# Order of work on VectorE and ScalarE changed at six waits of a hybrid encoder block

## The chip, the cores and the metric

The kernel runs as one program on all 8 cores of one Trainium2 chip. Every core computes 128 of the 1024 output rows and there is no exchange between cores. The metric is the device time of the slowest core, in microseconds (us). Cores 0 to 3 are one die, 4 to 7 the other. The time before is 360.66 us, the median of three runs (360.37 to 361.54).

## The reference, cut to what matters

One layer of an encoder with two token mixers. All numbers are float32.

```python
h = layer_norm(concat(meta, x), ln_emb_g, ln_emb_b)          # 16 meta tokens + 1024 tokens, 1024 wide
a_q, a_f, a_i, a_g, b_q, b_k, b_v, g_a, g_b = split(h @ w_in)
f = lb + (1 - lb) * sigmoid(a_f);  k = 1 - f;  v = a_i;  q = silu(a_q)
o = hgrn2_mix(q, k, v, log(f))          # per 64-token chunk: decayed attention inside, state across chunks
out_a = rms_norm(o) * a_norm_g * silu(a_g)
out_b = sliding_window_attention(rope(b_q), rope(b_k), b_v, sink)   # window 128, 8 query, 2 key heads
gates = sigmoid(concat(g_a, g_b) + b_gate)
merged = gates[:D] * (out_a @ w_proj_a) + gates[D:] * (out_b @ w_proj_b)
h = layer_norm(ALPHA * h + merged @ w_o, ln1_g, ln1_b)
ff = square(relu(h @ w_up)) @ w_down                          # 1024 -> 4096 -> 1024
return layer_norm(ALPHA * h + ff, ln2_g, ln2_b)[meta:]
```

## The kernel before, in words

**Split products.** Every large product is made of three matmuls in the format fp32r: each operand is written as a high part and a low part, and high*high, low*high and high*low are added in PSUM. The weights are read in *granules* of 512 KB, 128 partitions by 1024 numbers, 118 in all. For each granule the SyncE queue issues a DMA into `w_raw`; ScalarE copies it to `w_hi` (line 819, called by `w_high(upto)`, which handles all granules below `upto` not yet done); VectorE subtracts, `w_lo = w_raw - w_hi` (line 1083, called by `w_low(upto)` in the same way, called a *split* here; "split 17" is that of granule 17). There are 12 slots, used in a ring of 4 up to the last gate and as 12 after. A slot is refilled once TensorE has finished with its granule. Activations are split likewise: `hT_hi` by ScalarE, `hT_lo` by VectorE.

**Units.** TensorE works through a list of *units*, one per product of 512 columns (24 matmuls for 1024 rows of weight, 12 for 512 rows): `own_f, own_i, q, ext_f, ext_i, f0, own_kv, ext_kv, i0, bq, f1, g, i1, f2, i2, ...` for the input projection, with `f_j`, `i_j` for the tiles of earlier tokens; then `gate0` to `gate3`, `pb0`, `pb1` (attention branch), `pa0`, `pa1` (recurrence branch), `wo00, wo10, wo01, wo11` (output projection), and `up` and `down` of the feed-forward stage. Unit number u writes PSUM bank u % 2, so it waits until the result of unit u - 2 has been read: function `bank_free` waits for ScalarE's copy (`act_took`), and behind unit `g` also for VectorE's first product into `gg` (`dve_gg`, line 1314). So `bq` waits for the copies of `ext_kv`, and `f2` for `g`.

**Order.** Nothing is scheduled at run time. Each engine runs its own hand-written list in order, and waits on semaphores; an instruction that waits holds everything behind it on its engine.

The places of the change, in order of time:

- ScalarE near 66 to 73 us: `X` holds exponents of decays of six levels and one more; GpSimd makes them (lines 1558 to 1563), ScalarE takes the exponential of each (line 933), VectorE multiplies them (lines 1251 to 1256). Behind the seven exponentials stand the copies of `ext_kv` (`keys_and_values(1, ...)`: ktm, vmeta, vwin) and `w_high(18)`, then `values(1)` and `hT_high(3)`. TensorE does `i0`, the transposes of tile 3, `bq` (granules 14 to 17), decay sums, then `f1`, which needs `hT_lo` of tile 3.
- VectorE near 101 to 108 us: three copies into `Afull`, `stats_x(5)`, `norm_x(5)`, `decayed_keys(2)` (line 1158, waits for ScalarE's exponential `decays(2)`), a product of `QE` with `decay` (line 1310), two products into `gg` (1314, 1317). TensorE does `i1`, running sums, `keys_values(2)` (needs `eD` of line 1158 and ScalarE's copy `vv` of `i1`), then `f2`.
- Near 203 to 216 us: `gate(n)` on VectorE adds the bias into `gates` (line 1366), on ScalarE takes the sigmoid (line 1008). The squares of the recurrence output (line 1017) go to GpSimd, which makes `orms` in two small operations (lines 1538, 1539), and VectorE makes `o_gated` of it (line 1406). TensorE transposes `o_gated` after the first granule of `pb1`. `pb1` may start when VectorE's add of gate 3 has freed its bank.
- 216 to 239 us: `gated_attention(n)` makes `mb` (line 1400), `merged(n)` makes `ma` (lines 1419, 1421), `merged_low(kg)` makes `mT_lo` (line 1425). TensorE transposes `ma` of half 0 after the first granule of `pa1` and of half 1 behind `wo00`. Granules 38 to 41 belong to `pb`, 42 to 45 to `pa`, 46 to 53 to `wo`, 54 to 57 to `up0`.
- 239 to 254 us: `residual_stats` adds the residual half by half (line 1448), quarter by quarter for the last unit (1460), with the statistics (1443, 1463). In the first norm one split is put between the two halves. The norm follows in three pieces (columns 0 to 255, 256 to 511, 512 to 1023); `h1_low(piece)` makes `hT_lo` of each (line 1476). `up0` uses granule 54 with piece 0, 55 with piece 1, 56 and 57 with piece 2.

Of the kernel before, what the change touches and what calls it, by code (L numbers as in the profile page):

```python
# [134 lines left out]
def build(nc, x_own, x_ext, x_prior, ln_emb_g, ln_emb_b, weights, b_gate, lb_logits, a_norm_g, sink, ln1_g, ln1_b,  # L135
# [678 lines left out]
    def _(act):  # L814
# [116 lines left out]
        for n in range(NL + 1):  # L931
            act.wait_ge(pool_dec, min(2 * n + 2, 2 * NL + 1))
            fn(X[:, n, :], X[:, n, :], ACT.Exp).then_inc(act_E, 1)
        keys_and_values(1, "ext_kv")
        w_high(18)
# [70 lines left out]
        def gate(n):  # L1006
            act.wait_ge(dve_gate, n + 1)
            fn(gates[:, n, :], gates[:, n, :], ACT.Sigmoid).then_inc(act_gate, 1)
# [4 lines left out]
        gate(2)  # L1013

# [47 lines left out]
    def _(dve):  # L1062
# [183 lines left out]
        for n, h in enumerate(LEVELS):  # L1246
            dve.wait_ge(act_E, n + 1)
            parts = [z.rearrange("p (q h) -> p q h", h=2 * h) for z in (X[:, n, :], pin[:, 1, :], pin[:, 0, :])]
            left = [z[:, :, 0:h] for z in parts]
            right = [z[:, :, h:2 * h] for z in parts]  # L1250
            mark(V.tensor_tensor(left[0], left[0], left[1], ALU.mult))  # L1251
            mark(V.tensor_tensor(right[0], right[0], right[2], ALU.mult))  # L1252
# [4 lines left out]
        w_low(18)  # L1257
# [45 lines left out]
        V.tensor_copy(Afull[CHUNK:P, :, 1, :], Amat[CHUNK:P, :, :]).then_inc(dve_A, 1)  # L1303
        stats_x(5)
        norm_x(5)
        decayed_keys(2)
# [87 lines left out]
        w_low(44)  # L1394
        gate(3)

# [12 lines left out]
        gated_attention(0)  # L1409
        dve.wait_ge(act_oaT, 1)  # L1410
        V.tensor_tensor(oaT_lo[:, :, :].rearrange("p h n -> p (h n)"), ps[:, 7, :],
                        oaT_hi[:, :, :].rearrange("p h n -> p (h n)").bitcast(F32), ALU.subtract).then_inc(dve_oaT, 1)
        w_low(46)
        gated_attention(1)
        w_low(49)
# [13 lines left out]
        merged(0)  # L1429
        w_low(50)  # L1430
        merged_low(0)
        merged(1)
        w_low(51)
# [3 lines left out]
        def residual_stats(n, out, quarters, before, first, second, between=lambda: None):  # L1437
# [7 lines left out]
            for half, unit in ((1, before), (0, first)):  # L1445
                unit_done(dve, unit)
                hs = slice(HALF * half, HALF * (half + 1))
                mark(V.scalar_tensor_tensor(out[:, hs], res[:, hs], ALPHA, ps[:, 2 + half, :], ALU.mult, ALU.add))
                if half == 1:
                    between()  # L1450
# [31 lines left out]
        n1 = PRIOR + 2  # L1482
        residual_stats(n1, res, 1, "wo10", "wo01", "wo11", lambda: w_low(56))
        dve.wait_ge(ln1_in, 32)
        for piece, hs in enumerate(PIECES):
# [9 lines left out]
            if piece > 0:  # L1495
                h1_low(piece - 1)
        h1_low(2)
# [156 lines left out]
```

## Time and profile before

| | before |
|---|---|
| median of 3 runs | 360.66 us (360.37 to 361.54) |
| profiled execution, its own time | 360.52 us |
| span of its slowest core (core 0), first to last instruction | 358.5 us |
| spans of the 8 cores | 353.1 to 358.5 us |
| mean granted TensorE clock of the cores | 0.909 to 0.928 |
| TensorE matmuls busy | 327.7 us, 91% of the span |
| VectorE busy | 273.1 us, 76% |
| of it the 118 splits | 137.9 us |
| ScalarE busy | 209.6 us, 58% |
| DMA | 73.75 MB, 206 GB/s on average |

The profile shows one execution. Busy time of TensorE is modelled from its pipelined matmuls, so 91% does not say that it runs at its peak: the granted clock, a share of full speed, says how fast. Times of events below are us from the start of the span of core 0. In the name of a group, `ps<-w_hi,hT_hi` is what is written and from what.

### The profile page before, as it was taken

What the parts mean: (1) busy time and instruction counts of PE and PEld (TensorE: products, weight loads), DVE (VectorE), ACT (ScalarE), POOL (GpSimd) and SP (SyncE); (2) the same over time, 40 slices, a digit from 0 to 9 for tenths busy, and PEclk for the clock granted to TensorE, in tenths of its full rate; (3) what the DMA queues carried; (4) which work ended last, traced back from release to release, by engine and by line L of the source; (5) the groups of instructions that cost most, each with busy time, mean ns of one, the idle gap of its engine ahead of it and who ended that gap; (6) DMA issues with size and microseconds to landing.
All of it is one profiled execution on the core that took longest, in us unless ns stands there. A gap on an engine that the chain in (4) does not pass through costs nothing.

```text
span 358.5 us, 4384 instructions; the slowest of 8 cores (353.1 to 358.5 us)
## 1 busy us (share of the span) xinstructions
PE 327.7 (91%) x1649; PEld 265.5 (74%) x1649; DVE 273.1 (76%) x366; ACT 209.6 (58%) x279; POOL 31.5 (9%) x44
## 2 busy tenths in 40 slices
PE   2698999989979999999999979798999999999991
PEld 2486558768868787878788867586788888888881
DVE  1789679998981858885617897786897778769675
ACT  1465766646740567546517978270869659757730
POOL 1010007900010001000000050001000000000001
PEclk9788999989998999999999987897988889889897
DMA  7998640735326100044999996786699999999901
GB/s 164 357 341 245 209 125 3 205 117 177 87 94 177 59 0 2 0 118 102 316 297 321 316 303 204 202 265 198 191 299 325 324 338 319 324 346 340 346 14 59
DMA packets 22628, 73.75 MB, mean 206 GB/s; under 512 B 4048, under 2 KB 4432, under 8 KB 22480
## 3 DMA queue, kind: packets, MB, share of 16 engines
q1 hardware_dynamic: 22608, 73.48, 65.7%
q8 instruction: 13, 0.21, 0.3%
q14 instruction: 7, 0.06, 0.1%
HBM read 72.39 MB, written 1.05 MB: 205 GB/s over the span
## 4 chain that ended last, share of the span: by engine, by line
PE 59%; DVE 24%; DMA 5%; ACT 4%; issue 3%; SPq 2%; POOL 1%; POOLq 0%; DVEq 0%; ACTq 0%
PE ps L454 55%; DVE w_lo L1083 8%; DMA w_raw<-in_weights 5%; PE ps L540 2%; ACT w_hi L819 2%; DVE xb L1096 1%; SPq L378 1%; DVE hT_lo L1120 1%; DVE stats L1089 1%; PE ps L534 1%; DVE log_lo L1150 1%; DVE X L1252 1%; DVE X L1251 1%; POOL rstd L1539 1%; DVE eD L1158 1%
## 5 line engine op out<-in xcount | busy, mean ns | idle before, releaser
L1083 DVE TENSOR_TENSOR w_lo<-w_raw,w_hi 128x1024 fp32r<-128x1024 f32 x118 | 137.9, 1224 | 6.0 <-ACT w_hi L819 5.9
L819 ACT ACTIVATE w_hi<-w_raw 128x1024 fp32r<-128x1024 f32 x118 | 116.5, 1051 | 25.1 <-DMA w_raw<-in_weights 24.9
L454 PE MATMUL ps<-w_hi,hT_hi 128*128 128x512 f32 (+2 forms) x280 | 114.8, 410 | 5.8 <-DVE w_lo L1083 2.3
L454 PE MATMUL ps<-w_lo,hT_hi 128*128 128x512 f32 (+2 forms) x280 | 112.3, 401 | 0.0
L454 PE MATMUL ps<-w_hi,hT_lo 128*128 128x512 f32 (+2 forms) x280 | 112.0, 400 | 0.0
L454 PEld LDWEIGHTS ps<-w_hi,hT_hi 128*128 128x128 f32 (+1 forms) x280 | 54.2, 194 | 21.9 <-issue 7.1
L454 PEld LDWEIGHTS ps<-w_hi,hT_lo 128*128 128x128 f32 (+1 forms) x280 | 54.2, 194 | 13.0 <-issue 0.3
L454 PEld LDWEIGHTS ps<-w_lo,hT_hi 128*128 128x128 f32 (+1 forms) x280 | 53.9, 193 | 11.5 <-issue 0.3
L454 PE MATMUL ps<-w_hi,uT_hi 128*128 128x512 f32 (+1 forms) x68 | 28.1, 413 | 0.0
L454 PE MATMUL ps<-w_lo,uT_hi 128*128 128x512 f32 (+1 forms) x68 | 27.3, 402 | 0.0
L454 PE MATMUL ps<-w_hi,uT_lo 128*128 128x512 f32 (+1 forms) x68 | 27.3, 402 | 0.0
L1538 POOL TENSOR_SCALAR rstd<-mv 128x1 f32<-128x1 f32 x11 | 4.7, 424 | 230.2 <-DVE mv L1463 136.4
L819 ACT ACTIVATE hT_hi<-ps 128x1024 fp32r<-128x1024 f32 (+2 forms) x13 | 10.7, 826 | 17.8 <-PE ps L762 10.8
L1130 DVE TENSOR_TENSOR sg<-sg,omlrow 128x512 f32<-128x512 f32 (+1 forms) x8 | 5.5, 685 | 17.7 <-ACT sg L849 17.7
L849 ACT ACTIVATE sg<-ps 128x512 f32<-128x512 f32 (+1 forms) x8 | 4.7, 594 | 21.5 <-PE ps L454 21.5
L1039 ACT ACTIVATE ur<-ps 128x512 f32<-128x512 f32 x8 | 4.8, 598 | 20.6 <-PE ps L454 20.6
L1501 DVE TENSOR_TENSOR uT_lo<-ps,uT_hi 128x512 fp32r<-128x512 f32 x8 | 5.5, 690 | 14.3 <-ACT uT_hi L819 14.3
L454 PEld LDWEIGHTS ps<-w_hi,uT_lo 128*128 128x128 f32 x68 | 14.0, 206 | 2.6
L454 PEld LDWEIGHTS ps<-w_hi,uT_hi 128*128 128x128 f32 x68 | 14.1, 207 | 2.3
L454 PEld LDWEIGHTS ps<-w_lo,uT_hi 128*128 128x128 f32 x68 | 14.1, 207 | 2.3
L1096 DVE SCALAR_TENSOR_TENSOR xb<-xb,mv,lng 128x1024 f32<-128x1024 f32 x8 | 10.7, 1344 | 4.7 <-POOL rstd L1539 4.7
L1120 DVE TENSOR_TENSOR hT_lo<-ps,hT_hi 128x1024 fp32r<-128x1024 f32 x8 | 9.7, 1218 | 4.4 <-ACT hT_hi L819 4.3
(215 smaller groups left out, 404.5 us busy)
## 6 DMA issues: line engine op xcount, KB each, us to landing
w_raw<-in_weights SPq DMA_DIRECT2D x118, 512.0 KB, 6.8
xb<-in_x_prior SPq DMA_DIRECT2D x7, 512.0 KB, 7.5
gates<-in_b_gate SPq DMA_DIRECT2D x1, 1024.0 KB, 6.3
lng<-in_ln_g SPq DMA_DIRECT2D x2, 512.0 KB, 8.7
lnb<-in_ln_b SPq DMA_DIRECT2D x2, 512.0 KB, 9.8
xb<-in_x_own SPq DMA_DIRECT2D x2, 256.0 KB, 3.7
lng<-in_ln_emb_g SPq DMA_DIRECT2D x1, 512.0 KB, 8.1
lnb<-in_ln_emb_b SPq DMA_DIRECT2D x1, 512.0 KB, 8.9
```

Of the source, the lines that this page charges most:

```text
L378: sp.dma_start(w_raw[:, slot_of(g), :], weights[g]).then_inc(w_landed[slot_of(g)], 16)
L454: return nc.tensor.matmul(o, lhsT, rhs, start=start, stop=stop, skip_group_check=True)
L540: last = nc.tensor.transpose(ps[0:rows, bank, P * h:P * (h + 1)], src(h), ident[:, :])
L819: return fn(dst, src, ACT.Copy)
L849: fn(sg[0:rows, :], ps[0:rows, U[name] % 2, :], ACT.Sigmoid).then_inc(act_unit, 1)
L1039: fn(ur[:, b % 2, :], ps[:, b % 2, :], ACT.Relu).then_inc(act_ur, 1)
L1083: V.tensor_tensor(w_lo[:, s, :], w_raw[:, s, :], w_hi[:, s, :].bitcast(F32), ALU.subtract).then_inc(dve_wlo, 1)
L1096: link(V.scalar_tensor_tensor(tile, tile, mv[:, i % 2, 0:1], g, ALU.subtract, ALU.mult))
L1120: V.tensor_tensor(hT_lo[:, s, :, :].rearrange("p k n -> p (k n)"), ps[:, 2:4, :].rearrange("p b n -> p (b n)"), hT_hi[:, s, :, :].rearrang ...
L1130: link(V.tensor_tensor(sg[0:rows, :], sg[0:rows, :], omlrow[0:rows, :], ALU.mult))
L1501: V.tensor_tensor(uT_lo[:, b % 2, :, :].rearrange("p k n -> p (k n)"), ps[:, 6 + b % 2, :], uT_hi[:, b % 2, :, :].rearrange("p k n -> p (k ...
L1538: link(G.tensor_scalar(dst, src, scale, eps, ALU.mult, ALU.add))
```

## The change

It moves calls and changes arguments of `w_low` and `w_high`; no computation is added or left out. The indices of the splits are moved as follows: split 17 between two levels; 38, 39 before gate 3 and 40, 41 behind it; 42 to 53 one or two at a time between the steps of the branches; 55 from between the residual's halves to behind the third scale.

```diff
@@ ScalarE @@
         for n in range(NL + 1):
+            if n == 3:
+                keys_and_values(1, "ext_kv")
+            elif n == 5:
+                w_high(18)
             act.wait_ge(pool_dec, min(2 * n + 2, 2 * NL + 1))
             fn(X[:, n, :], X[:, n, :], ACT.Exp).then_inc(act_E, 1)
-        keys_and_values(1, "ext_kv")
-        w_high(18)
         values(1)
...
         gate(2)
+        w_high(43)
         act.wait_ge(pe_o, 1)
@@ VectorE @@
         for n, h in enumerate(LEVELS):
+            if n == 4:
+                w_low(18)
             dve.wait_ge(act_E, n + 1)
...
         V.tensor_tensor(QE[:, :], QE[:, :], pin[:, 0, :], ALU.mult).then_inc(dve_X, 1)
-        w_low(18)
         meta_state()
...
+        decayed_keys(2)
         stats_x(5)
         norm_x(5)
-        decayed_keys(2)
...
         gate(2)
-        w_low(44)
+        w_low(40)
         gate(3)
+        w_low(42)
...
         gated_attention(0)
+        w_low(43)
...
-        w_low(46)
+        w_low(44)
         gated_attention(1)
-        w_low(49)
+        w_low(45)
...
         merged(0)
+        w_low(46)
+        merged_low(0)
+        w_low(48)
+        merged(1)
         w_low(50)
-        merged_low(0)
-        merged(1)
-        w_low(51)
         merged_low(1)
         w_low(55)
...
-        residual_stats(n1, res, 1, "wo10", "wo01", "wo11", lambda: w_low(56))
+        residual_stats(n1, res, 1, "wo10", "wo01", "wo11")
...
             if piece > 0:
                 h1_low(piece - 1)
+        w_low(57)
         h1_low(2)
```

## Rows read from the trace of the kernel before

**Rows 1.** Waits of TensorE: us in total, times, longest.

```profile
PE ps L540 <- DVE ma L1421: 2.6, 1, 2.6
...
PE ps L454 <- DVE gates L1366: 2.2, 1, 2.2
PE ps L454 <- ACT vwin L819: 2.0, 1, 2.0
PE ps L454 <- DVE eD L1158: 2.0, 1, 2.0
```

**Rows 2.** Windows: stretch; busy PE, PEld, DVE, ACT, POOL; PEclk, DMA share, GB/s.

```profile
108.27:111.68 3.41, 3.41 (x9) 2.64 (x8) 0.27 (x1) 0.00 (x0) 0.00 (x0) 0.50 0.98 238
...
261.97:277.08 15.11, 15.11 (x64) 12.57 (x63) 12.89 (x13) 11.42 (x16) 0.00 (x0) 0.81 1.01 323
253.95:351.00 97.05, 96.76 (x416) 80.69 (x416) 78.38 (x76) 66.78 (x80) 0.00 (x0) 0.88 0.88 287
```

**Rows 3.** Timelines of ScalarE, VectorE, TensorE, 66 to 87: start, us, what.

```profile
66.22 2.70 ACT L933 ACTIVATE X<-X 128x512 f32<-128x512 f32 x5
...
72.67 0.27 ACT L819 ACTIVATE vwin<-ps 64x128 f32<-64x128 f32 x1
...
76.45 1.21 DVE L1083 TENSOR_TENSOR w_lo<-w_raw,w_hi 128x1024 fp32r<-128x1024 f32 x1
...
78.18 1.21 DVE L1120 TENSOR_TENSOR hT_lo<-ps,hT_hi 128x1024 fp32r<-128x1024 f32 x1
...
80.80 0.39 PE L454 MATMUL ps<-w_hi,hT_hi 128*128 128x512 f32 x1
...
86.24 0.39 PE L454 MATMUL ps<-log_hi,upto_r 128*128 128x512 f32 x1
```

**Rows 4.** Timelines of ScalarE, VectorE, TensorE, 100 to 109.

```profile
100.49 0.60 ACT L878 ACTIVATE eD<-ps 128x512 f32<-128x512 f32 x1
104.53 0.60 ACT L819 ACTIVATE vv<-ps 128x512 f32<-128x512 f32 x1 [3.44 <-PE ps L454]
...
100.92 1.42 DVE L1089 BATCH_NORM_STATS2 stats<-xb 128x6 f32<-128x512 f32 x2
...
106.06 0.75 DVE L1158 SCALAR_TENSOR_TENSOR eD<-kk,valid,eD 128x512 f32<-128x512 f32 x1
...
107.06 0.68 DVE L1314 TENSOR_TENSOR gg<-gg,ps 128x512 f32<-128x512 f32 x1
...
108.00 0.53 PE L454 MATMUL ps<-w_hi,hT_hi 128*128 128x512 f32 x1
```

**Rows 5.** One window, one group of the page, and timelines, 206 to 219.

```profile
208.60:239.20 30.60, 25.86 (x102) 20.36 (x101) 24.72 (x31) 19.80 (x29) 4.79 (x2) 0.82 0.77 232
...
L1538 POOL TENSOR_SCALAR rstd<-mv 128x1 f32<-128x1 f32 x11 | 4.7, 424 | 230.2 <-DVE mv L1463 136.4
...
206.32 6.89 DVE L1083 TENSOR_TENSOR w_lo<-w_raw,w_hi 128x1024 fp32r<-128x1024 f32 x6
...
218.21 0.69 DVE L1411 TENSOR_TENSOR oaT_lo<-ps,oaT_hi 128x512 fp32r<-128x512 f32 x1 [2.09 <-ACT oaT_hi L819]
...
209.49 3.78 POOL L1538 TENSOR_SCALAR orms<-osum 128x4 f32<-128x4 f32 x1 [55.00 <-ACT o_squares L1017]
...
209.43 0.43 PE L454 MATMUL ps<-w_lo,obT_hi 128*128 128x512 f32 x1
...
211.26 0.43 PE L454 MATMUL ps<-w_hi,obT_lo 128*128 128x512 f32 x1
```

**Rows 6.** Timelines of VectorE and TensorE, 239 to 267.

```profile
239.76 1.22 DVE L1083 TENSOR_TENSOR w_lo<-w_raw,w_hi 128x1024 fp32r<-128x1024 f32 x1
...
251.98 0.69 DVE L1476 TENSOR_TENSOR hT_lo<-ps,hT_hi 128x512 fp32r<-128x512 f32 x1 [2.65 <-ACT hT_hi L819]
252.59 13.70 DVE L1083 TENSOR_TENSOR w_lo<-w_raw,w_hi 128x1024 fp32r<-128x1024 f32 x12
...
253.95 0.52 PE L454 MATMUL ps<-w_hi,hT_hi 128*128 128x512 f32 x1 [0.89 <-DVE w_lo L1083]
```

More of the change, by code:

```diff
@@ L1429, in _, with residual_stats @@
         merged(0)
+        w_low(46)
+        merged_low(0)
+        w_low(48)
+        merged(1)
         w_low(50)
-        merged_low(0)
-        merged(1)
-        w_low(51)
         merged_low(1)
         w_low(55)
-        def residual_stats(n, out, quarters, before, first, second, between=lambda: None):
+        def residual_stats(n, out, quarters, before, first, second):
             quarter = HALF // 2
@@ L1448, in residual_stats @@
                 mark(V.scalar_tensor_tensor(out[:, hs], res[:, hs], ALPHA, ps[:, 2 + half, :], ALU.mult, ALU.add))
-                if half == 1:
-                    between()
             settle()
```

## The prediction

> **What bounds the kernel now.** I read the waits of TensorE first, since TensorE has little idle time and the end of the run is a stage of dense matmuls. Four of its waits lie where the diff works: 2.0 us for ScalarE's copy of the second key/value unit, 2.0 us for VectorE's decayed keys, 2.2 us for the last gate, 2.6 us for the merge of the branches [rows 1]. A fifth, 0.89 us for a split behind the residual norm, stands on a matmul [rows 6]. Next I read the clock: the granted clock was 0.50 (the 1.2 GHz level) for 3.41 us right after the decayed-key wait, and in the feed-forward stage it averaged 0.88, with stretches of 0.81 such as the one of 15.11 us [rows 2]. A lost microsecond of idle can therefore be worth more than itself, or less. Then I read both sides of each wait: what the releasing engine does before it, and which *other* condition of the same waiting matmul comes true last. That decides this case.
>
> Units of cost: a split on VectorE (w_lo) is 1.14 us (12 in 13.70 us) [rows 6]; a VectorE instruction of 512 columns lasts 0.68 us by its row [rows 4], and since the rows of a chain overlap by some 0.08 (13.70 us for twelve splits against 12 x 1.22) I take 0.6 for one of a chain; a matmul of 512 columns starts every 0.227 us at full clock ((86.24 - 80.80)/24) [rows 3] and every 0.261 us at 0.81 ((211.26 - 209.43)/7) [rows 5].
>
> **Part 1, key/value copies and split 17.** ScalarE ran five exponentials without a break (66.22 to 68.92); the three copies came only at 72.25 to 72.94, behind two more exponentials that wait for GpSimd [rows 3]. Ahead of the fourth they end near 68.5. So the unit bq starts when TensorE's transposes end, near 71.0, not behind the last copy at 73.2. Split 17, which bq needs after 18 matmuls (71.0 + 18 x 0.227 = 75.1), moves from 76.45-77.6 [rows 3] to behind four of six levels: the levels after it and two products of 512 columns fill the 2.5 us between, so it ends near 75.1. bq with its decay sums then ends near 77.0 in place of 80.8. But the next unit, f1, needs VectorE's hT_lo of its tile, which ends at 79.4 [rows 3]; VectorE has the same instructions before it in either order. The wait of 2.0 us comes back as one of 2.4 us behind VectorE. f1 starts at 79.45, not 80.80; if the clock is at half after this idle, 3.4 us of it cost 1.6, and f1 ends at 86.5 against 86.24. The 1.3 us that may be left end at the next VectorE results (the normed tile, and the products that release the cross term), since VectorE is the chain to 107.7. Value: 0; bounds -0.3 (gain) to +0.5.
>
> **Part 2, decayed keys.** They move ahead of statistics and norm of tile 5, from 106.06 to the first moment that both VectorE (free at 100.92) and ScalarE's exponential (100.49 + 0.60 = 101.09) allow: 101.1 to 101.9 [rows 4]. keys_values(2) then waits for ScalarE's copy vv, which ends at 105.13, so it runs at 105.2 instead of 106.86: 1.6 us earlier. The step after it, the unit f2, needs its PSUM bank, and that is released by VectorE's first product into gg, 107.06 to 107.74; f2 started at 108.00 [rows 4]. That product stands behind everything that moved. VectorE waits 0.2 us for the exponential (nothing is queued that could run meanwhile) and does the same work: gg ends at 107.96, f2 starts at 108.2. The idle of 2 us lies behind keys_values(2) instead of ahead of it, and the half clock [rows 2] is likely to follow as before. Value: +0.2; bounds -0.3 to +0.5. From here to the last gate everything runs relative to TensorE and shifts along.
>
> **Part 3, last gate to merge.** All times in the frame of before. VectorE's chain from 208.6 (two of the six splits from 206.32 done [rows 5]) to 239.2 is 24.72 us busy and so 5.9 idle [rows 5], and it contains the same instructions in both orders. So only its idle counts:
> - gate 3 add 208.6-209.2 (its unit is complete at 208.5: the first matmul at 0.81 is near), two splits to 211.5. TensorE's pb1 follows pb0 (last start 211.26) at once; before it waited for the add at 213.1.
> - ScalarE puts one more w_hi (about 1.0 us) ahead of the squares, which before ended when GpSimd began, 209.49: now 210.5. GpSimd's two orms operations took 3.78 and about 1.0 us [rows 5]. The first ended at 213.27, when the run of splits ended (206.32 + 6.89 = 213.21). The same operation for rstd takes 0.42 on average [rows 5]. I take it that the splits hold it: it ends when VectorE goes idle at 211.5, the second by 212.4. Bounds for orms: 211.3 and 215.4 (its full 4.8 us again). VectorE idle 0.9.
> - o_gated (1.1) to 213.5, mb to 214.1, split 42 to 215.2, oaT_lo to 215.9. Transposes of o_gated sit between the two granules of pb1 (213.1; 213.6 to 214.0), ScalarE's copy is ready at 214.9, so VectorE has no idle there (before, 2.09 us [rows 5]). pa0 starts at 216.0 against 219.0.
> - split 43, mb, split 44 to 218.8. pa0 has 12 matmuls, 3.1 us, complete at 219.4: idle 0.6. Merge 0 (two instructions) to 220.8. Before, it stood behind three splits until 226.5.
> - split 45 to 221.9 (TensorE waits 0.4 for it), mT copy at 222.3: idle 0.4; mT_lo to 223.0; splits 46, 47 to 225.2; merge 1 to 226.6; splits 48, 49; mT_lo 229.5; five splits to 235.3.
>
> Idle 1.9 in place of 5.9: split 54 ends 4.0 us earlier (235.3 against 239.2). TensorE meets waits of 0.3 to 0.5 for splits 45, 46, 48 but no 2-us one, and the output projection ends near 236.5; its second half is wanted at 238.0.
>
> The Trainium skill, page "SBUF — State Buffer", section "Who interferes with whom", says that a VectorE instruction with two SBUF inputs contends with a GpSimd one that reads SBUF, the later one blocked until the other is through. One split would hold orms only to about 209.9 by this; the row shows a whole run of them. By either, orms is out by 211.6 in the new order, and the sum is the same.
>
> **Part 4, residual norm.** Split 55 (1.14 us, at 239.76, between the two residual adds [rows 6]) leaves the chain: the norm is reached 4.0 + 1.1 = 5.1 us earlier. It returns with split 56 behind the third scale, ahead of h1_low(2). There VectorE idled 2.65 us for ScalarE before [rows 6], which covers the 2.3 of the two splits. So granule 56, before at 253.95 after a wait of 0.89 and about 1.0 lost, now follows granule 55: another 1.0. Bounds 0 to 1.2: without the cover (pieces ready sooner than the two splits) h1_low(2) is late by up to 0.7.
>
> **Sum.** From the profiled execution (360.52; its span 358.5, 2.0 around it; the median 360.66 is 0.04% away): +0.2 - 4.0 - 1.1 - 1.0 = -5.9, so 354.6. The feed-forward stage (97.05 us at 0.88 [rows 2]) is TensorE's and only moves. Before, about 30 us of 0.81 fell on the stretch 209 to 254, where waits hid them in part; with that stretch six us shorter a little more falls on dense matmuls: 3 us at 0.261 for 0.227 cost 0.4. Forecast **355.0**.
>
> **Rivals.**
> 1. *orms takes its time by itself.* For: the row of 3.78. Against: the 0.42 mean. o_gated starts 3.0 later than above; 358.0.
> 2. *The second wait and its half clock really go.* If f2 followed keys_values(2) at once: 1.6 and 1.6 us more, 351.8. Against: f2's bank is free only after gg; the start 108.00 fits it.
> 3. *Transfers.* Slots free earlier only as fast as TensorE frees them; with DMA at 0.77 in this stretch and 1.01 later [rows 2, 5] a late granule could take half the gain: 358. Against: ScalarE and VectorE run granules behind the landings.
> 4. *A permanent 0.81.* Mechanism: fewer idles keep the load up, so 0.81 no longer alternates with 1.0. At 0.88 some 63% of the stage was at 0.81 (0.12/0.19), 61 us; the other 36 us at 0.261/0.227 cost 5.4: 360.0. By the clock alone, 97.05 x 0.88/0.81 = 105.4, it is 8.4 and 363.0. Against: rows show the stretch ended after 15.11 us though TensorE was busy all through [rows 2]. The Trainium skill, "TensorE: Matmul & The Clock Gate", section "Seeing it yourself", has a limiter of 13/16 that holds while several cores of a die run dense matmuls; the trace shows its value but not the holding.
> 5. *Slower: half clock between gate and norm.* Many small waits in place of two large ones, each followed by 0.50. Place: 211.5 to 236. At half clock 72 matmuls x 0.45, 24 of half width x 0.23 and transposes of 2 us need 40: the projection ends at 251, nine later than before, 369. It decides when TensorE loses over 7.6 us there (1.5 of slack, 6.1 of gain), that is with half clock on 15 of the 25 us. Against: in the rows half clock follows only idles of 2 us.
>
> **Chances and range.** Forecast 0.72; rival 1 0.08; 2 0.04; 3 0.04; 4 0.07 (0.05 of it within 0.3%, 0.02 slower); 5 0.04; no effect at all 0.01. Under 0.3% (1.1 us) a change can't be told from none. Faster 0.88, same 0.06, slower 0.06. The lower bounds of parts 1, 2 and 4 together give 353.7 and the clock may add or take a microsecond, so the range goes from 352.3, near rival 2, up to 358.3, which takes in rivals 1 and 3; rival 2 and most of 4 and 5 are left out, some 0.15.
>
> **What would show it.** Part 1: the wait on ScalarE's vwin gone, a new one of about 2.4 us on hT_lo near 77, f1 ending near 86. Part 2: eD near 101, keys_values(2) near 105, f2 no earlier than 108. Part 3: waits on gates and ma gone, orms' first operation ending with the second split, split 54 four us earlier, VectorE idle below 2.5 us. Part 4: no wait before granule 56; feed-forward stage still 97 us. Wrong if f2 starts before 107, if orms takes 4.8 us again, or if that stage's mean clock falls below 0.85.

## The result, and the profile after

The change runs in 356.94 us (median of ten runs, 356.07 to 365.46) against 360.83 for the kernel before (median of ten beside them, 360.06 to 363.88). The ratio is 0.988 with a 95% interval of 0.9847 to 0.9913 (runs that a lowered clock on part of the cores disturbed are left out of the ratios, as far as they can be told apart, which leaves two of six runs for part 3 alone and three of nine for part 4 alone further down). Forecast were 355.0 us and a range of 352.3 to 358.3. So the sign and the range held. Of the 5.7 us expected, 1.8 did not come by the medians and 1.3 by the ratio. The profiled execution took 356.10 us, against 360.52 before; its slowest core is core 2.

First the waits of TensorE on core 2 of the changed kernel (us in total, times, longest):

```profile
PE ps L454 <- DVE w_lo L1086: 3.0, 5, 1.3
PE ps L454 <- issue: 2.2, 1, 2.2
PE ps L454 <- DVE gg L1318: 1.8, 1, 1.8
PE ps L454 <- DVE hT_lo L1114: 1.7, 1, 1.7
PE ps L454 <- DVE hT_lo L1481: 0.7, 1, 0.7
PE ps L762 <- DVE res L1475: 0.6, 1, 0.6
PE ps L454 <- ACT vv L819: 0.4, 1, 0.4
PE ps L540 <- DVE o_gated L1411: 0.4, 1, 0.4
```

All four waits of [rows 1] are gone: `ma`, `gates`, `vwin` and `eD`. In their place stand one on `gg` (1.8), one put down to "issue" (2.2), and small ones behind splits (`w_lo`, five times, 3.0 together). A list of waits alone would have promised more than the 4.4 us that the profiled execution shows; two of the four waits only changed their names.

The place of the "issue" wait is the start of unit f1. Timeline of TensorE, changed kernel, core 2 (start, us, what, idle before):

```profile
79.19 0.39 PE L454 MATMUL ps<-log_lo,after_r 128*128 128x512 f32 x1
81.76 0.47 PE L454 MATMUL ps<-w_hi,hT_hi 128*128 128x512 f32 x1 [2.19 <-issue]
...
107.98 1.13 PE L454 MATMUL ps<-vv,eD 128*128 128x128 f32 x8 [0.39 <-ACT vv L819]
110.91 0.77 PE L454 MATMUL ps<-w_hi,hT_hi 128*128 128x512 f32 x1 [1.80 <-DVE gg L1318]
```

And of VectorE, the same core:

```profile
79.86 0.68 DVE L1166 COPY S<-ps 128x512 f32<-128x512 f32 x1
80.45 1.21 DVE L1123 TENSOR_TENSOR hT_lo<-ps,hT_hi 128x1024 fp32r<-128x1024 f32 x1
...
103.83 0.75 DVE L1161 SCALAR_TENSOR_TENSOR eD<-kk,valid,eD 128x512 f32<-128x512 f32 x1 [0.69 <-ACT eD L878]
...
109.63 0.42 DVE L1314 TENSOR_TENSOR QE<-QE,decay 128x256 f32<-128x256 f32 x1
109.97 0.68 DVE L1318 TENSOR_TENSOR gg<-gg,ps 128x512 f32<-128x512 f32 x1
```

The tile `hT_lo` ends at 81.66 and the matmul starts at 81.76: the wait called "issue" is the one on VectorE that part 1 forecast. Further down, `eD` is ready at 104.58 and the keys times values follow ScalarE's copy at 107.98, but the next unit starts at 110.91, right behind the product into `gg` (109.97 + 0.68 = 110.65).

The third part shows in GpSimd's two operations and what follows. GpSimd of the changed kernel, core 0:

```profile
211.37 1.25 POOL L1544 TENSOR_SCALAR orms<-osum 128x4 f32<-128x4 f32 x1 [57.52 <-ACT o_squares L1020]
212.71 1.02 POOL L1545 TENSOR_TENSOR orms<-orms,neghalf 128x4 f32<-128x4 f32 x1
```

VectorE of the same core:

```profile
209.61 0.69 DVE L1370 TENSOR_TENSOR gates<-ps,gates 128x512 f32<-128x512 f32 x1
210.22 2.35 DVE L1086 TENSOR_TENSOR w_lo<-w_raw,w_hi 128x1024 fp32r<-128x1024 f32 x2
213.76 1.13 DVE L1411 SCALAR_TENSOR_TENSOR o_gated<-ps,orms,gg 128x128 f32<-128x128 f32 x4 [1.19 <-POOL orms L1545]
...
220.76 0.69 DVE L1425 TENSOR_TENSOR ma<-ps,gates 128x512 f32<-128x512 f32 x1 [0.68 <-PE ps L454]
...
230.72 5.76 DVE L1086 TENSOR_TENSOR w_lo<-w_raw,w_hi 128x1024 fp32r<-128x1024 f32 x5
...
245.35 2.35 DVE L1086 TENSOR_TENSOR w_lo<-w_raw,w_hi 128x1024 fp32r<-128x1024 f32 x2
247.61 0.68 DVE L1481 TENSOR_TENSOR hT_lo<-ps,hT_hi 128x512 fp32r<-128x512 f32 x1
```

The two splits end at 212.57, GpSimd's first operation at 212.62. Before, the same operation took 3.78 us under a longer run of splits [rows 5]. The last pair of splits, at 245.35, sits ahead of the last `hT_lo`, which before began after 2.65 us of idle [rows 6] and now after none.

Windows of the changed kernel (stretch; busy PE, PEld, DVE, ACT, POOL with counts; granted clock, DMA share, GB/s). The first and last are core 2, the others core 0:

```profile
110.91:114.50 3.59, 3.59 (x10) 2.86 (x11) 0.53 (x1) 0.00 (x0) 0.00 (x0) 0.58 0.98 361
...
173.35:188.50 15.15, 15.15 (x61) 12.51 (x61) 4.25 (x6) 5.16 (x7) 0.00 (x0) 0.81 1.00 293
209.61:236.40 26.79, 25.13 (x109) 19.30 (x108) 24.51 (x29) 20.08 (x30) 2.27 (x2) 0.89 0.96 280
...
255.00:351.00 96.00, 92.00 (x397) 76.84 (x395) 76.58 (x78) 63.87 (x76) 1.69 (x2) 0.87 0.86 284
```

From gate 3 to the last split ahead of the residual, VectorE is idle for 26.79 - 24.51 = 2.3 us, against 5.9 [rows 5]. On core 2 the half clock stands behind f2's start, as in [rows 2]; in this execution five of the eight cores have it there, and five had it before. And core 0 has a stretch of 0.81 at 173 to 188, in a stage that nothing in the change touches; before, that window of core 0 had 1.00.

Table 1 cuts the run at starts of matmuls, in us, each a mean over the eight cores of one profiled execution. "Cross" is the cross term, "norm" the transposes of tile 5, pb0 the first unit of the gated branch, granule 56 the one of [rows 6], "FF" the feed-forward stage from there to the last matmul.

| kernel | first unit to cross | to f2 | cross to norm | norm to pb0 | pb0 to granule 56 | FF |
|---|---|---|---|---|---|---|
| before | 83.1 | 92.9 | 16.2 | 94.2 | 44.9 | 94.7 |
| changed | 82.9 | 93.0 | 16.6 | 94.8 | 38.8 | 95.7 |

Mean span: 356.27 before, 352.20 after, so -4.07. By stage: start of the first unit +0.26; up to the norm +0.15; norm to pb0 +0.69; pb0 to granule 56 -6.09; feed-forward +1.0; the tail -0.07. The edited stages gave what was expected of them; two stages without an edit became 1.7 us longer.

### The profile page after: what moved, and what is told of

It is laid out like the page before. It is cut to its first block, busy times and chain, and to the rows that moved or that the text cites. A ratio compares the mean times of both kernels' runs of the same rounds, so it can differ in the third digit from the quotient of the medians.

```text
span 354.1 us, 4384 instructions; the slowest of 8 cores (349.2 to 354.1 us)
## 1 busy us (share of the span) xinstructions
PE 325.6 (92%) x1649; PEld 263.6 (74%) x1649; DVE 272.5 (77%) x366; ACT 209.8 (59%) x279; POOL 28.2 (8%) x44
## 4 chain that ended last, share of the span: by engine, by line
PE 66%; DVE 13%; ACT 6%; DMA 5%; issue 3%; SPq 3%; POOL 2%; POOLq 0%; DVEq 0%; ACTq 0%
PE ps L454 63%; DMA w_raw<-in_weights 5%; DVE w_lo L1086 4%; ACT w_hi L819 3%; SPq L378 2%; PE ps L540 2%; PE ps L534 2%; DVE xb L1099 1%; DVE stats L1092 1%; DVE hT_lo L1123 1%; DVE stats L1450 1%; POOL orms L1545 1%; POOL rstd L1545 1%; ACT gates L1010 0%; POOL rstd L1544 0%
## 5 line engine op out<-in xcount | busy, mean ns | idle before, releaser
L1544 POOL TENSOR_SCALAR rstd<-mv 128x1 f32<-128x1 f32 x11 | 3.8, 345 | 229.1 <-DVE mv L1468 131.5
L819 ACT ACTIVATE hT_hi<-ps 128x1024 fp32r<-128x1024 f32 (+2 forms) x13 | 10.6, 825 | 18.3 <-PE ps L762 10.2
L534 PE MATMUL ps<-ident,xb 128*128 128x128 f32 x72 | 10.7, 294 | 5.0 <-DVE xb L1195 5.0
## 6 DMA issues: line engine op xcount, KB each, us to landing
lnb<-in_ln_emb_b SPq DMA_DIRECT2D x1, 512.0 KB, 10.2
```

What stands on the lines that cost most here:

```text
L534: last = nc.tensor.transpose(ps[:, 2 + k // 4, P * (k % 4):P * (k % 4 + 1)], xb[:, i % 3, P * k:P * (k + 1)], ident[:, :])
L819: return fn(dst, src, ACT.Copy)
```

## The experiments

The theory at this point: the parts do what the prediction says, the parts add up, and the missing 1.8 us is the 0.81 clock. The rival: the parts disturb each other, or the order of the change itself makes the later stages slower. The runs came in three calls, each on a chip of its own, called A, B and C here, with the kernel before run beside them. The record does not name the chip of the result; no profile of A, B or C shows its long alternation of 0.81 and 1.00 on every core, so it is treated here as a fourth. "Expected" is what was written before each ran.

Table 2, the same stages for all experiments (FF as lowest to highest core, since the cores differ; "half clock" is the number of cores with it behind f2's start, "at 0.81" the number of cores at that clock nearly throughout the feed-forward stage, the others being at 1.00):

| kernel, chip | to cross | to f2 | cross to norm | half clock | pb0 to granule 56 | FF | at 0.81 |
|---|---|---|---|---|---|---|---|
| part 1, A | 82.5 | 92.3 | 15.9 | 3 | 44.3 | 90.4 to 92.1 | 0 |
| part 2, A | 82.8 | 92.9 | 15.9 | 1 | 44.3 | 90.1 to 101.0 | 4 |
| part 3, A | 82.4 | 92.3 | 16.6 | 6 | 41.0 | 90.0 to 100.9 | 4 |
| part 4, A | 82.8 | 92.9 | 16.7 | 6 | 41.8 | 89.7 to 92.3 | 0 |
| change, B | 83.7 | 93.8 | 16.7 | 5 | 39.4 | 90.6 to 101.4 | 6 |
| `gg` moved, B | 82.3 | 90.4 | 13.6 | 0 | 38.7 | 101.2 to 101.4 | 8 |
| squares earlier, B | 83.1 | 93.2 | 16.1 | 2 | 38.6 | 89.6 to 101.4 | 4 |
| `hT_lo` earlier, B | 84.1 | 94.2 | 15.9 | 1 | 38.5 | 90.0 to 101.3 | 4 |
| change, C | 83.0 | 93.1 | 15.8 | 1 | 39.0 | 90.0 to 92.0 | 0 |
| both (`gg`, squares), C | 83.0 | 91.1 | 13.6 | 0 | 38.4 | 89.5 to 93.9 | 0 |
| both, rotations later, C | 82.4 | 90.4 | 13.6 | 0 | 38.4 | 90.1 to 91.2 | 0 |
| part 1 again, C | 83.1 | 92.8 | 15.2 | 0 | 44.0 | 89.3 to 91.9 | 0 |

**Part 1 alone**: the copies of `ext_kv`, and granule 17 on both engines (copy and split), all else as before.

```diff
+            if n == 3:
+                keys_and_values(1, "ext_kv")
+            elif n == 5:
+                w_high(18)
...
-        keys_and_values(1, "ext_kv")
-        w_high(18)
...
+            if n == 4:
+                w_low(18)
...
-        w_low(18)
```

> The kernel before with part 1 alone: the copies of ext_kv ahead of the fourth exponential, w_high(18) ahead of the sixth, split 17 between levels. My theory: VectorE is the chain up to f2, so the 2.0 us wait on vwin goes and one of 2.4 to 2.5 us on hT_lo of tile 3 comes near 77; f1 ends within 0.5 us of before, f2 starts at 108.0 +- 0.5 in the frame of core 0, time 0 (-0.3 to +0.5 us). Rival (TensorE is the chain there): f2 starts 2 to 3.9 us earlier and the time falls by 2 us or more. On the feed-forward stage (start of granule 56 to the last matmul), mean of the 8 cores: 94.7 in the profile before, 95.7 in that of the change. If its length depends on the density of the work ahead of it, it is 94.7 here and 95.7 in the kernels with part 3 or 4; if it is the clock of the one execution, it scatters by a microsecond without regard to the kernel.

Measured: 357.37 us (median) beside 358.37 for the kernel before, ratio 0.9958 (0.9924 to 0.9991). The wait on `vwin` is gone and one of 2.2 us called "issue" stands in its list of waits.

The granted clock behind that wait differs between cores. Windows of 4 us from the start of f1 and from the start of f2, core 0 and then core 2 of this execution:

```profile
80.68:84.68 4.00, 4.00 (x12) 3.14 (x13) 3.07 (x16) 2.64 (x4) 0.55 (x2) 0.64 0.64 208
109.19:113.19 4.00, 4.00 (x19) 3.31 (x19) 0.54 (x1) 0.00 (x0) 0.00 (x0) 1.00 0.94 348
...
80.19:84.19 4.00, 4.00 (x18) 3.29 (x19) 3.06 (x16) 2.59 (x3) 0.56 (x2) 1.00 0.91 283
108.68:112.68 4.00, 4.00 (x12) 3.15 (x12) 0.54 (x1) 0.00 (x0) 0.00 (x0) 0.57 0.67 183
```

Core 0 has half clock for a part of the first window (its mean is 0.64) and full clock behind f2; on core 2 it is the other way round.

But 0.4% is 1.5 us, where the forecast was nothing, so it was run again in the last call:

> Part 1 alone once more. Its first time was 0.9958 of before (0.9924 to 0.9991) though none of its stages was shorter: own_f to f2 92.3 us against 92.3 and 92.9 in the single parts 3 and 4, where this region is as before. Theory (no effect; the first interval missed by chance): ratio 0.998 to 1.002, own_f to f2 92 to 93.5. Rival (part 1 gains 1.5 us): ratio 0.996 again and own_f to f2 at least 1 us below the changed kernel's.

Measured: 356.08, ratio 0.996 (0.9934 to 0.9986). Two chips agree, so the gain is taken as real: 1.4 us. The second sign that was named for it did not come: up to f2 there are 92.8 us, only 0.3 fewer than in the change on the same chip. Part of the gain can be placed, behind f2: from the first unit to the norm of tile 5 these two runs have 98.4 and 98.3 us, where part 3 and part 4, which keep the old order there, have 99.0 and 99.5; and the half clock behind f2's start is on 3 of their 16 cores, against 12 of 16. In its place half clock stands behind the new wait at f1 on 9 of the 16 cores. There f1 and its sums take 7.1 to 7.2 us and not 5.5, TensorE's idle ahead of keys times values shrinks from 2.1 us to 1.5 to 1.6, and none of the nine has half clock behind f2; the three that have it are among the other seven. This is what the cores have in common; no run forced the one and watched the other. It is not the whole gain either, since part 2 alone has nearly the same stretch (98.6 us) and no gain in time.

**Part 2 alone**: `decayed_keys(2)` ahead of statistics and norm of tile 5.

> The kernel before with part 2 alone: decayed keys ahead of statistics and norm of tile 5. My theory: keys_values(2) starts about 1.5 us earlier, behind ScalarE's copy vv; f2 starts 0.2 us later than before because its bank is released by VectorE's first product into gg; a wait of 2.0 us on gg; time 0 to +0.4 us. Rival (f2 was held by the decayed keys): f2 starts 1.6 us earlier and no half clock follows, time -1.6 to -3.2 us.

Measured: ratio 1.0022 (0.9974 to 1.0071). From the cross term to keys times values there are 7.2 us, where the kernels with the old order have 8.5 to 8.8, and to f2 10.1 against 9.7 to 10.1. The wait moved, the unit behind it did not come earlier. Half clock follows f2's start on one core of eight, with an idle of 1.8 us ahead of it, split from the 0.4 ahead of keys times values.

**Part 3 alone**: the order from the last gate to the merge.

```diff
         gate(2)
+        w_high(43)
...
-        w_low(44)
+        w_low(40)
         gate(3)
+        w_low(42)
...
         merged(0)
+        w_low(46)
+        merged_low(0)
+        w_low(48)
+        merged(1)
```

> The kernel before with part 3 alone: one more w_high ahead of the squares, splits 38 to 50 moved between gate, branches and merge. My theory: pb0 start to merge transposes 4.9 to 5.2 us shorter, split 54 and the norm 4.0 us earlier, time -4.0 us (-3 to -4.5). Rival (the clock gives the gain back): pb0 to the norm is 4 us shorter all the same, but the stages at dense matmuls get longer by 1 to 2 us and the time falls by 2 to 3 us only.

Measured: ratio 0.9888 (0.9855 to 0.9922), that is -4.0 us. From pb0 to granule 56 it has 41.0 us, 3.3 fewer than parts 1 and 2 on this chip (44.3). In its profile the waits on `ma` and `gates` are gone, while those on `vwin` (2.0) and `eD` (1.9) remain, as they should.

**Part 4 alone**: no split between the residual's halves, one more behind the third scale.

> The kernel before with part 4 alone: split 55 out of the residual norm, 55 and 56 behind the third scale. My theory: the norm 1.1 us earlier, the wait before granule 56 gone (1.0), together -2.1 us. Rival 1 (only the wait moves): the output projection ends too late for the earlier norm, -1.0 us. Rival 2 (the clock gives it back): granule 56 starts 2.1 us earlier after the merge and the time falls by less than 1.5 us. If parts 3 and 4 add up, their gains give 6.1 us; the change as a whole gave 3.9 to 4.3 us.

Measured: ratio 0.9936 (0.9909 to 0.9964), -2.3 us where 2.1 were forecast; from pb0 to granule 56 it is 2.5 us shorter than parts 1 and 2. GpSimd's operation in the old order of the gate is held as before, on another chip (profile of part 4, GpSimd, core 7):

```profile
212.47 3.78 POOL L1539 TENSOR_SCALAR orms<-osum 128x4 f32<-128x4 f32 x1 [55.36 <-ACT o_squares L1017]
```

The product of the four ratios is 0.9805, and by their intervals it is uncertain by about 0.007.

**The change itself, on chip B.**

> The changed kernel itself, beside the experiments. Theory A (the order of instructions gives 6 us from the gate to the feed-forward stage, and stretches at granted clock 0.81 took part of it back on the chip of the first result): if the cores of a die show no 0.81 here, as in the single parts, the feed-forward stage is 90 to 92 us in both orders and the time falls by 5.5 to 6.5 us (1.5 to 1.8%). Rival B (the loss belongs to the change, wherever it runs): the time falls by 4 us (1.1 to 1.2%) here too, and a stage outside the edited ones is 1.5 to 2 us longer at full clock.

Measured: 359.02 us beside 363.35, and a ratio of 1.0137 (0.9922 to 1.0352). It decides nothing: the kernel before was seen from 354.8 to 367.4 us on this chip. Why shows in the profile of the change. Feed-forward windows of two cores of one execution, core 2 and then core 0:

```profile
254.10:354.60 100.50, 96.16 (x395) 80.44 (x393) 75.80 (x77) 62.83 (x75) 1.69 (x2) 0.81 0.86 267
262.00:277.00 15.00, 15.00 (x60) 12.49 (x60) 11.13 (x11) 9.29 (x11) 0.00 (x0) 0.81 1.01 309
...
262.00:277.00 15.00, 15.00 (x70) 12.37 (x69) 12.31 (x13) 12.91 (x17) 0.00 (x0) 1.00 1.00 316
```

In the same 15 us of the same program, TensorE is busy throughout on both cores and puts through 60 matmuls at 0.81 and 70 at 1.00. Core 2 stays at 0.81 over the whole stage, 101.0 us; the cores at 1.00 took 89.3 to 93.9, whatever the kernel (table 2). It goes by pairs of neighbours: windows from 262 to 322 us of this execution, of TensorE alone, here of cores 0 and 1, then 2, then 7:

```profile
262.00:322.00 60.00, 60.00 (x275) 1.00 1.00 325
262.00:322.00 60.00, 58.85 (x268) 1.00 1.00 325
...
262.00:322.00 60.00, 60.00 (x240) 0.81 1.00 320
...
262.00:322.00 60.00, 60.00 (x240) 0.81 0.99 322
```

Cores 0 and 1 have 1.00 and the other six 0.81. In part 2 it was cores 0, 1, 4 and 5 that had 0.81, in part 3 and in the `hT_lo` run cores 2, 3, 6 and 7. The Trainium skill, "TensorE: Matmul & The Clock Gate", section "Seeing it yourself", describes a limiter of 13/16 that takes a whole die and holds while the dense load lasts. Core 2 agrees with the holding, for 100 us; that cores 0 and 1 of the same die kept 1.00 does not agree with a whole die. On the chip of the result 0.81 alternated with 1.00 [rows 2], and in the four profiled executions on chip C no core had it in this stage, under the same load. The measurement decides: one program meets all three.

**The change itself, on chip C.**

> The changed kernel once more, as the reference of the three beside it. By the stages: own_f to f2 as in its other two profiles (92.7 to 94.4 us, mean of the cores near 93.4), gate to granule 56 38.4 to 40.1 us against 44 to 45 with the order of before, feed-forward stage 90 to 92 us on cores at full clock and 101 on cores at 0.81, whatever the kernel. If the stage is shorter than 90 or between these without a change of the clock in it, the reading that the clock alone sets it is wrong. Time -1.1 to -1.7% of before where both find the same clock.

Measured: 350.96 us (350.49 to 351.5) beside 357.43, ratio 0.982 (0.979 to 0.985): -6.4 us, a little more than the 1.1 to 1.7% expected here and within the 5.5 to 6.5 us that theory A named on chip B, and 90.0 to 92.0 us for the feed-forward stage on every core. Where 0.81 hardly takes part, the whole change brings what was forecast for its steps (-5.9), and it agrees with the product of the parts, so within that precision the parts add up. The stages split it otherwise than forecast: from pb0 to granule 56 there are 39.0 us against 44.0 in part 1 again, which keeps the old order there on the same chip, so 5.0 and not 6.1 less; part 1's 1.4 would make up the rest.

The rival that the new order slows the later stages falls. With it the feed-forward stage is as short as that of part 4 (89.7 to 92.3), which leaves the order of the gate alone. And from the norm to pb0, where the result had 94.8 us, all twelve profiles on A, B and C have a mean of 93.3 to 93.5, old order and new.

**What f2 waits for**: in the changed kernel, the first product into `gg` goes ahead of the decayed keys.

```diff
+        act_took(dve, "g")
+        V.tensor_tensor(gg[:, :], gg[:, :], ps[:, U["g"] % 2, :], ALU.mult).then_inc(dve_gg, 1)
         decayed_keys(2)
```

> The changed kernel with VectorE's first product into gg (the one that frees f2's bank) ahead of decayed keys, statistics and norm of tile 5. My theory (gg is what f2 waited for): keys_values(2) as in the change, the 2.0 us wait on gg gone, from the cross term to f2 8.2 us and not 10.1, and f2 to the transposes of tile 5 in 5.55 us where half clock made 7.1 before; time -1.9 to -3.5 us against the change. Rival 1 (norm of tile 5 or the log sums then come late): f2 starts 1.9 us earlier and the same time is waited for at the transposes of tile 5 or in i2; time 0. Rival 2 (f2 was held by decayed keys alone): f2 starts as in the change.

Measured in its profile (TensorE, core 6):

```profile
106.75 1.13 PE L454 MATMUL ps<-vv,eD 128*128 128x128 f32 x8 [0.39 <-ACT vv L819]
107.63 0.48 PE L454 MATMUL ps<-w_hi,hT_hi 128*128 128x512 f32 x1
```

VectorE of the same core:

```profile
101.93 0.69 DVE L1309 TENSOR_TENSOR gg<-gg,ps 128x512 f32<-128x512 f32 x1
102.61 0.75 DVE L1161 SCALAR_TENSOR_TENSOR eD<-kk,valid,eD 128x512 f32<-128x512 f32 x1
```

And the clock of the same core behind that start, then over 100 us of the feed-forward stage:

```profile
107.63:112.00 4.37, 4.37 (x22) 3.62 (x21) 1.79 (x3) 0.28 (x1) 0.00 (x0) 1.00 0.64 164
250.00:350.00 100.00, 96.62 (x396) 80.83 (x394) 75.86 (x77) 62.98 (x76) 1.68 (x2) 0.81 0.84 270
```

f2 starts 0.9 us behind the keys times values without any idle, on all cores 10.1 - 8.1 = 2.0 us earlier after the cross term, and the clock stays at 1.00. From the cross term to the norm it is 13.6 us against 16.7 in the change on this chip, where five of eight cores had half clock behind f2, and against 15.8 on chip C, where one had: 2.2 to 3.0 us for one moved instruction. This shows that `gg` held f2 in the changed kernel. The time of the run, 357.67 us with a ratio of 1.0016 (0.9951 to 1.0081), does not show it, since all eight cores ran the last stage at 0.81 (101.2 to 101.4 us).

**Squares without the extra copy**: in the changed kernel ScalarE's `w_high(43)` ahead of the squares is taken out (that piece is then made a call later).

```diff
         gate(2)
-        w_high(43)
```

> The changed kernel without the added w_high ahead of the squares: granule 42's high part comes behind them again. My theory (the squares start 1.0 us earlier, and GpSimd's orms operations, held by VectorE's splits, get in at the short gaps around the gate's add or end with split 41): orms is there when split 41 ends, VectorE's 0.9 us of idle before o_gated goes, pb0 to the norm is 0.5 to 0.9 us shorter, time -0.5 to -0.9 us. Rival 1 (orms is held to the end of the run of splits and its second operation lies behind it in any case): o_gated starts as in the change, within 0.2 us; time 0. Rival 2: split 42, whose high part comes 0.4 us later, becomes late, and the time rises by up to 0.4 us.

Measured, GpSimd of its core 6:

```profile
211.07 1.06 POOL L1543 TENSOR_SCALAR orms<-osum 128x4 f32<-128x4 f32 x1 [56.04 <-ACT o_squares L1019]
212.22 1.87 POOL L1544 TENSOR_TENSOR orms<-orms,neghalf 128x4 f32<-128x4 f32 x1
```

VectorE of that core:

```profile
210.87 2.35 DVE L1085 TENSOR_TENSOR w_lo<-w_raw,w_hi 128x1024 fp32r<-128x1024 f32 x2
214.13 1.13 DVE L1410 SCALAR_TENSOR_TENSOR o_gated<-ps,orms,gg 128x128 f32<-128x128 f32 x4 [0.91 <-POOL orms L1544]
```

The squares come 1.0 us earlier, and only 0.27 of it arrives (pb0 to the first unit of the other branch 7.63 instead of 7.90). The first operation now ends inside the pair of splits, the second is held until they end (213.22) and runs 0.87 beyond. So the pair of splits sets `orms`, not the squares, which is nearly what the first rival said. On the chip of the result five of the eight cores had this timing, and 7.63 us, without the edit. The ratio of 1.0107 (1.0073 to 1.014) is again one of clocks: 89.6 to 101.4 us in the last stage.

**`hT_lo` of tile 3 earlier**: in the changed kernel it goes into the levels, behind split 17.

```diff
             if n == 4:
                 w_low(18)
+                hT_low(3)
...
         meta_state()
-        hT_low(3)
```

> The changed kernel with hT_lo of tile 3 right behind split 17, ahead of the last two levels, so that f1 can start when bq and its sums end. My theory (VectorE is the chain from 67 to f2): the wait of 2.5 us on hT_lo goes, f1 starts 2.4 us earlier, and a wait of 3 to 4 us comes at the transposes of tile 4, which need VectorE's norm; the first running sums come earlier, f2 stays within 0.3 us, time 0 (-0.3 to +1.6 if half clock follows). Rival (TensorE's time up to f2 counts): f2 starts 2 us earlier, time -2 us.

Measured, waits of TensorE on core 7:

```profile
PE ps L534 <- DVE xb L1100: 3.2, 1, 3.2
...
PE ps L454 <- DVE gg L1318: 1.8, 1, 1.8
```

The "issue" wait is gone and f1 ends 2.8 us earlier (12.8 instead of 15.7 us after tile 3's transposes), but the stretch to the end of the next unit grows from 18.6 to 23.0, with a new wait of 3.2 us for the normed tile 4. Together the two are 1.6 us longer. f2 is not earlier: 94.2 us after the first unit against 93.8 in the change on the same chip. VectorE is the chain up to f2, and a wait within it only moves. Time 360.81, ratio 1.0171 (1.009 to 1.0251), with the clocks of this chip in it.

**Both, on chip C**: `gg` moved and the squares without the extra copy.

> The changed kernel with both of the moves tried singly: the first product into gg ahead of decayed keys, and no w_high ahead of the squares. Theory: they add, since they touch different stages: cross term to f2 8.07 us, f2 to the transposes 5.57 on every core, pb0 to pa0 7.63 in place of 7.90: -2.3 us against the change, -3.9 where half clock stood behind f2's start. Rival: the earlier part is given back between f2 and the last gate, where the stage of 93.35 us grows.

Measured: 348.15 us, ratio 0.974 (0.9705 to 0.9775), 2.8 us faster than the change in the same call, where 2.3 to 3.9 were expected. Cross term to f2 and pb0 to the other branch are 8.07 and 7.63 us on every core, and from the norm to pb0 it stays at 93.35, so nothing is given back there.

The feed-forward stage took 93.9 us on core 0 and 89.5 on core 2 of this execution, both at clock 1.00, so the clock alone does not set it. The text ahead of the run of the change on chip C named this as the sign against that reading. Core 0: what TensorE and ScalarE waited for in this stage, and the window:

```profile
PE ps L454 <- DVE w_lo L1085: 4.0, 5, 1.2
...
ACT w_hi L819 <- DMA w_raw<-in_weights: 14.7, 23, 2.7
...
244.50:338.30 93.80, 89.77 (x416) 73.16 (x415) 78.50 (x73) 70.04 (x81) 0.00 (x0) 1.00 0.91 297
```

TensorE waited 4.0 us for splits in this stage, VectorE 10.1 us for ScalarE's copies of weights, and ScalarE 14.7 us for weights to land. Every core at 1.00 in this stage has such waits of ScalarE, 8.0 to 14.7 us in total over all the profiles, and the cores at 0.81 nearly throughout have 0.5 or less. The DMA share does not tell the two apart, it is 0.98 to 1.01 from 262 to 322 us at either clock; the waits of ScalarE do.

**Both, and the rotations later**: the rotations of the keys and of the query move on VectorE from ahead of tile 4 to behind `decayed_keys(2)`.

> As the kernel with both moves, and VectorE's rotations of keys and queries (about 2.7 us of its time) put behind decayed keys of tile 2, from ahead of the norm of tile 4 and of forget(2). Theory (VectorE is the chain from 67 us to the cross term): the transposes of tile 4 and with them g come about 1.5 us earlier (norm of tile 4 stands 1.8 us earlier, hT_lo of tile 3 stays), the cross term 1.4 to 1.8 us earlier after own_f, own_f to f2 near 89 us in place of 90.5. Rival 1 (TensorE's f1, at half clock behind its wait, is the chain): cross term within 0.3 us. Rival 2 (the rotations are then late): the wait appears at the attention transposes behind f2, same time.

Measured: 347.26 us (346.72 to 349.51), ratio 0.9732 (0.9694 to 0.977), the lowest median of the study: 3.7 us below the change beside it, 10.2 below the kernel before. From the kernel with both moves (0.974) it can't be told apart. The cross term came 0.65 us earlier, not 1.4 to 1.8, and two profiles of one kernel on different chips differ there by as much (83.0 and 83.7 for the change). The wait at f1's start is as long as ever ("issue" 2.2).

## Why the prediction was right or wrong, step by step

**Part 1 (forecast 0, bounds -0.3 to +0.5; measured -1.4 alone, twice).** The mechanism is as written: the wait on `vwin` becomes one on `hT_lo`, 2.2 us by the row against 2.4. The half clock behind f1 that it priced at 1.6 us came on 9 of 16 cores and cost that (7.1 to 7.2 us against 5.5). Missed is the size: it took half clock behind f1 and behind f2 as independent. Where f1 had it, f2 did not, and 0.5 to 1.1 us come out of the stretch up to tile 5's norm, all of it behind f2's start. In the changed kernel's own profile this gain does not show: five cores of eight have half clock behind f2, as before, and the stretch up to the norm is 0.15 us longer.

**Part 2 (forecast +0.2; measured within noise, 1.0022).** The path is right, with both halves of the statement shown: keys times values 1.3 to 1.7 us earlier (forecast 1.6), f2 0 to 0.4 later, and the `gg` experiment names what holds it. The half clock was expected to follow as before and came on one core of eight in part 2 alone, without a gain in time. Rival 2, f2 right behind keys and values, is what happens only when `gg` moves too; its 3.2 us compare with 2.2 to 3.0 measured.

**Part 3 (forecast -4.0; measured -4.0 alone).** The last split ahead of the residual ends 30.8 us after pb0's start before and 27.1 after, on core 0 of the chip of the result: -3.7. On chip A the mean over the cores from pb0 to granule 56 is 3.3 us shorter with part 3 alone, so the -4.0 of its time may be in part chance, or lie in the choice of the slowest core. VectorE's idle is 2.3 where 1.9 were forecast. Most of the difference is one term: the first operation of `orms` ends 0.05 us behind the splits, the second begins 0.09 later and takes 1.02, so `o_gated` waits 1.19 and not 0.9. Rival 1, an operation of 3.8 us by itself, falls by the row of 1.25 us that ends with the second split. The rule cited from the Trainium skill, page "SBUF — State Buffer", section "Who interferes with whom", has the later instruction blocked until the other is through; the row of 3.78 us under four splits and the new row of 1.25 under one and a bit both end with the last split of the run.

**Part 4 (forecast -2.1; measured -2.3 alone).** Right. pb0 to granule 56 is -6.09 us in the profile of the result against -6.1 for parts 3 and 4. On chip C it is -5.0, so the agreement to the tenth belongs to that chip and execution. Of the wait ahead of that granule (0.89, [rows 6]) 0.1 or less is left.

**Clock (forecast +0.4; measured about +1.7). This is the step that failed in size.** The prediction looked for more 0.81 only inside the six microseconds won. In the profile 0.69 us came in the stage from the norm to pb0, which no edit touches, and 1.0 in the feed-forward stage, 94.3 to 97.2 us against 93.7 to 96.5. Chip C shows that the order alone does not bring it: there the whole change gives -6.4 us. "Still 97 us" was thus right for the slowest core, but the length of the stage goes with the granted clock (90 to 92, 94 to 97 or 101 us for the changed kernel) and at 1.00 also with the landings of weights, and the forecast gave this term no range of its own beyond a microsecond. Whether the added 0.69 and 1.0 of the result's chip would come again there was not tried.

**Rivals 3, 4 and 5.** Transfers: the DMA share of the window from gate to residual rose from 0.77 to 0.96 and ScalarE, which takes up each granule first, waited for landings 0.2 us at most between pb0 and granule 56, so transfers did not decide there. (TensorE's own list can't show it: it never waits for a weight directly.) In the feed-forward stage they do count once the clock is 1.00. A permanent 0.81 exists, but not as a consequence of fewer idles: chips A and B have it in some executions and on some pairs of cores, in kernels of the old order as of the new (part 2 has 44.3 us from pb0 to granule 56, the long idles kept), and chip C in none of its four profiled ones. The half clock between gate and norm: the mean granted clock of the window is 0.89 against 0.82 [rows 5], and TensorE is busy for 25.1 of its 26.8 us, so many small waits did not bring the half clock.

Open stay the cause of part 1's gain beyond the half clock, why half clock behind f1 and behind f2 exclude each other so nearly, and what decides between 1.00 and 0.81 for a program of this kind.

## What to carry to other kernels

Before a wait is removed, look for the other condition of the same waiting instruction and of the next one behind it: two waits here came back under another name (2.2 and 1.8 us) because a second VectorE result came at nearly the same time, and one moved instruction (`gg`) was worth 2.2 to 3.0 us once it was named. Where a GpSimd operation is on the path, what VectorE runs beside it sets its length, so count from the end of VectorE's run. Read the clock of each stage on more than one chip before a shortfall of a per cent is put down to the order of the instructions; here two stages that no edit touches were 1.7 us longer on one chip, while on another the whole change had its full worth. And when TensorE is the limit at a lowered clock, look at who waits for landings when the clock is full: the next limit may be close behind.

## What the runs showed of the hardware

- The granted clock of a stage of dense matmuls on all cores was 0.81 in stretches on the chip of the result, 0.81 for 100 us on two, three or four pairs of neighbouring cores in six of eight profiled executions on chips A and B, and 1.00 on every core in the four profiled executions on chip C. The stage took 94 to 97, 101 and 89.3 to 93.9 us, and matmuls of 512 columns started every 0.227 or 0.261 us: a factor of 1.15, where the clocks have 1.23.
- On cores at 1.00 ScalarE's copies waited 8.0 to 14.7 us in total for weights in this stage, on cores at 0.81 nearly throughout 0.5 or less, with a DMA share of 0.98 to 1.01 in either case.
- A GpSimd operation on 4 columns that starts while VectorE runs splits without a break ends with the last of them: 3.78 us under four, 1.25 under the rest of one and one more. If the second operation starts under them, it ends 0.87 us (212.22 + 1.87 - 213.22) beyond; alone it takes 1.02. So starting under them gains 0.28 against ending 1.15 behind (212.71 + 1.02 - 212.57 = 1.16 in the row above).
- A wait can stand under "issue" though an engine releases it: `hT_lo` ended at 81.66, the matmul came at 81.76.
- With one 2-us idle less, on `gg`, the half clock behind f2's start left all eight cores in each of three runs; with a wait there (on `gg` or `eD`) it came on 0 to 6 of eight.
- Half clock behind one wait went with none behind the next: in the six profiles with a wait both at f1 and ahead of f2, 3 of the 29 cores with half clock behind f1 had it behind f2, and 13 of the 19 others.
